# The last norm and residual of a two-block transformer kernel, moved to token rows

## The chip, the cores and the metric

The kernel runs on one core of one Trainium2 chip. The metric is device time in microseconds (us): 2765.14 is the median of three runs before the change (2763.76 to 2766.41). The profile is of one more execution, which took 2757.4 us.

## The reference, cut to what matters

One sequence of 256 tokens with 2048 channels, all in float32. Two layers of a first block (gated convolution, differential attention, attention over a memory) are followed by a second block (window attention, a gated linear attention, a feed-forward part with a causal convolution). The second block ends so:

```python
mod = c_act @ w_mod[l] + b_mod[l]
sh1, sc1, g1, sh2, sc2, g2 = jnp.split(mod, 6, axis=-1)
...
h = _rms_norm(x, ffn_norm_pre[l]) * (1.0 + sc2[:, None]) + sh2[:, None]
y = _conv_ffn(h, w_up[l], conv_w[l], conv_b[l], w_down[l])
x = x + g2[:, None] * _rms_norm(y, ffn_norm_post[l])
```

`_rms_norm(y, w)` is y times 1/sqrt(mean of y squared over the 2048 channels + 1e-6), times w. So each token has one factor, and each channel has one gain, g2 times w. The change concerns the last line alone, and the time at which the last sixteenth of `mod` is made.

## The kernel before, in words

Activations lie with channels on the 128 partitions: X and Y are 16 tiles of 128 channels by 256 tokens. Every large product is a stage: weights in units of 512 KB (4 by 128 input channels, 256 output channels, float32), and a pair is two output tiles. SP loads a unit into one of five slots (RAW). ACT rounds it to WH (L433), DVE takes the rest WL = RAW - WH (L442), and PE multiplies WH with the high and low half of the activations (L393, 512 columns) and WL with the high half (L395, 256 columns). WH and WL are rings of four units: at step w ACT and DVE prepare unit w + 4 after PE has finished unit w. A unit has eight pairs of products. After the last unit of a pair, ACT copies the high half out (HIGH, L509) and DVE adds (L543, and L554 for Y).

All orders are written out by hand. Each engine walks the same stages and steps and does extra work at chosen steps; `(j, q)` is unit q of pair j. SP issues loads in one fixed order, each when the load five places ahead has been used; a load is a weight unit or a row block of w_mod (a modulation step, 512 KB, multiplied and added into MODACC by DVE at L1588). Sixteen steps make one of twelve blocks; two units behind the last step of a block PE sums its columns (L1599, `pe_modulation`) and one unit later DVE adds the bias (L1615) and, behind blocks 3, 5, 9 and 11, derives a gain (L1629). MOD_STEPS says at which units of which stages the steps stand.

The feed-forward part has four stages: up0 (24 pairs of four units), down0 (8 pairs of 6), up1 (20 of 4), down1 (8 of 5, 40 units). In an up-stage DVE also does the gate convolution at q = 2 (L565 to L570) and the value convolution, product and split at the end of the pair. In down1 the pairs add to Y; ACT squares finished chunks of four tiles (`act_squares`, L680), DVE adds the four square tiles to one (`dve_presum`, L664 and L666) and PE multiplies that with a matrix of ones (`presummed_sums`, L672), so that the sum over channels stands on all partitions. The last chunk is not presummed (`chunk_sums`, L649).

After down1: ACT makes 1/sqrt by Ln and Exp over 128x256 (L688, L689). DVE scales each Y tile by gain and factor and adds a chunk of four to X (`dve_post_norm`, L1479 and L1484). PE transposes chunk by chunk into PSUM (SC and OU in turn, `pe_end`, L1743), eight 128x128 transposes each. ACT (chunks 0, 2, L1839) and DVE (1, 3, L1751) copy them to TOKENS, and SP stores all 2 MB by one DMA (L361) when all four are copied.

## Time and profile before

| what | us |
|---|---|
| median of 3 runs | 2765.14 (2763.76 to 2766.41) |
| the profiled execution | 2757.4 |
| its span | 2755.5 |
| PE busy (matmul) | 2635.5 |
| DVE busy | 1972.4 |
| ACT busy | 1314.8 |
| last product of down1 ends, in the span | 2726.38 |
| store issued | 2748.68 |

The span goes from the first to the last event of the execution; the profiled execution's own time is 1.9 us more. Times in the timelines are us from the span's start. A matmul record's end is modelled, so records overlap; what an inserted instruction costs PE is read from the starts of the products around it. PE is in order, as is every engine: an instruction that waits holds up all behind it.

### The profile page before, as it was taken

What the parts mean: (1) busy time and instruction counts of PE and PEld (TensorE: products, weight loads), DVE (VectorE), ACT (ScalarE), POOL (GpSimd) and SP (SyncE); (2) the same over time, 40 slices, a digit from 0 to 9 for tenths busy, and PEclk for the clock granted to TensorE, in tenths of its full rate; (3) what the DMA queues carried; (4) which work ended last, traced back from release to release, by engine and by line L of the source; (5) the groups of instructions that cost most, each with busy time, mean ns of one, the idle gap of its engine ahead of it and who ended that gap; (6) DMA issues with size and microseconds to landing.
All of it is one profiled execution on the core that took longest, in us unless ns stands there. A gap on an engine that the chain in (4) does not pass through costs nothing.

```text
span 2755.5 us, 37486 instructions
## 1 busy us (share of the span) xinstructions
PE 2635.5 (96%) x14929; PEld 2266.8 (82%) x14929; DVE 1972.4 (72%) x2602; ACT 1314.8 (48%) x1744; POOL 11.6 (0%) x63
## 2 busy tenths in 40 slices
PE   6999999999999988999989999999799999999997
PEld 6888888788888877888878888888588888888886
DVE  4787676777776667665666676886688886788864
ACT  5554555444455545344444555444444443444442
POOL 0000000000000100000000000000000000000000
PEclk9999999999999998999999999999899999999998
DMA  5688554678755465855446688887366669866662
GB/s 194 190 260 266 154 159 145 200 237 270 245 157 158 142 208 182 267 153 153 137 153 214 214 258 269 271 271 248 90 187 187 184 205 297 269 192 190 192 214 84
DMA packets 570759, 555.73 MB, mean 202 GB/s; under 512 B 18231, under 2 KB 545226, under 8 KB 569818
## 3 DMA queue, kind: packets, MB, share of 16 engines
q1 hardware_dynamic: 570586, 553.34, 64.9%
q8 instruction: 118, 1.93, 0.3%
q14 instruction: 55, 0.45, 0.0%
HBM read 551.18 MB, written 2.10 MB: 201 GB/s over the span
## 4 chain that ended last, share of the span: by engine, by line
PE 82%; DVE 10%; ACT 5%; issue 2%; SPq 0%; DMA 0%; POOL 0%; ACTq 0%; DVEq 0%; POOLq 0%
PE ACC L393 50%; PE ACC L395 25%; DVE WL L442 2%; ACT WH L433 2%; PE OU L881 1%; ACT PROB L906 1%; PE SC L649 1%; DVE PROB L936 1%; PE OU L1599 1%; PE SC L860 1%; DVE MX L939 1%; PE SC L889 1%; DVE MODACC L1588 0%; PE SC L848 0%; DVE Y L1479 0%
## 5 line engine op out<-in xcount | busy, mean ns | idle before, releaser
L393 PE MATMUL ACC<-XH,WH 128*128 128x512 f32 x6096 | 2181.0, 402 | 48.8 <-issue 22.0
L395 PE MATMUL ACC<-XH,WL 128*128 128x256 f32 x6096 | 1710.6, 281 | 0.0
L433 ACT ACTIVATE WH<-RAW 128x1024 fp32r<-128x1024 f32 x852 | 900.0, 1058 | 1255.0 <-PE ACC L395 1224.8
L442 DVE TENSOR_TENSOR WL<-RAW,WH 128x1024 fp32r<-128x1024 f32 x852 | 1035.3, 1220 | 642.8 <-ACT WH L433 639.9
L393 PEld LDWEIGHTS ACC<-XH,WH 128*128 128x128 f32 x6096 | 1152.0, 189 | 337.1 <-issue 43.7
L395 PEld LDWEIGHTS ACC<-XH,WL 128*128 128x128 f32 x6096 | 1157.9, 190 | 5.4 <-issue 3.8
L393 PE MATMUL ACC<-AH,WH 128*128 128x512 f32 x704 | 247.0, 396 | 0.0
L1588 DVE SCALAR_TENSOR_TENSOR MODACC<-RAWMOD,CACT,MODACC 128x1024 f32<-128x1024 f32 x180 | 230.2, 1279 | 0.6 <-DMA RAWMOD<-in_w_mod 0.4
L395 PE MATMUL ACC<-AH,WL 128*128 128x256 f32 x704 | 196.3, 279 | 0.0
L393 PEld LDWEIGHTS ACC<-AH,WH 128*128 128x128 f32 x704 | 132.1, 188 | 31.4
L395 PEld LDWEIGHTS ACC<-AH,WL 128*128 128x128 f32 x704 | 132.6, 188 | 0.1
L509 ACT ACTIVATE HIGH<-ACC 128x512 f32<-128x512 f32 (+1 forms) x211 | 113.1, 536 | 10.2 <-PE ACC L395 10.2
L529 DVE TENSOR_TENSOR PR<-ACC,HIGH 128x512 f32<-128x512 f32 x64 | 43.7, 683 | 2.3 <-ACT HIGH L509 2.3
L570 DVE SCALAR_TENSOR_TENSOR CV<-U,PARAM,CV 128x256 f32<-128x256 f32 x88 | 42.7, 485 | 3.1
L568 DVE SCALAR_TENSOR_TENSOR CV<-U,PARAM,CV 128x256 f32<-128x256 f32 x88 | 42.6, 484 | 3.1
L906 ACT ACTIVATE PROB<-PROB,NM 128x256 f32<-128x256 f32 x80 | 39.8, 498 | 6.0 <-DVE NM L945 4.6
L531 DVE TENSOR_TENSOR PR<-PR,RSTD 128x512 f32<-128x512 f32 x56 | 38.7, 692 | 1.9
L566 DVE TENSOR_SCALAR CV<-U,PARAM 128x256 f32<-128x256 f32 x88 | 36.4, 413 | 3.2
L565 DVE TENSOR_TENSOR U<-ACC,HIGH 128x256 f32<-128x256 f32 x88 | 36.7, 418 | 0.6 <-ACT HIGH L509 0.6
L649 PE MATMUL SC<-PR,ONES 128*128 128x256 f32 x64 | 20.4, 484 | 17.0 <-ACT PR L680 17.0
L534 DVE TENSOR_TENSOR PR<-ACC,HIGH 128x512 f32<-128x512 f32 x46 | 31.4, 684 | 4.2 <-ACT HIGH L509 4.2
L543 DVE TENSOR_TENSOR SUM<-ACC,HIGH 128x512 f32<-128x512 f32 x40 | 27.3, 683 | 9.6 <-ACT HIGH L509 9.6
(256 smaller groups left out, 1237.8 us busy)
## 6 DMA issues: line engine op xcount, KB each, us to landing
RAW<-in_w_in SPq DMA_DIRECT2D x408, 512.0 KB, 4.5
RAWMOD<-in_w_mod SPq DMA_DIRECT2D x192, 512.0 KB, 4.6
RAW<-in_w_up SPq DMA_DIRECT2D x176, 512.0 KB, 4.6
RAW<-in_w_out SPq DMA_DIRECT2D x96, 512.0 KB, 4.7
RAW<-in_w_down SPq DMA_DIRECT2D x88, 512.0 KB, 4.3
RAW<-in_w_mem_kv SPq DMA_DIRECT2D x32, 512.0 KB, 4.5
RAW<-in_w_branch_gla SPq DMA_DIRECT2D x32, 512.0 KB, 4.8
RAW<-in_w_branch_attn SPq DMA_DIRECT2D x16, 512.0 KB, 5.0
```

Source lines behind the costliest of these rows:

```text
L393: pe.matmul(bank, k.WH[:, w % RING, kc, cols], x, start=tile == 0, stop=False)
L395: mm = pe.matmul(bank[:, 0:T], k.WL[:, w % RING, kc, cols], x[:, 0:T], start=False, stop=tile == tiles - 1)
L433: act.activation(k.WH[:, slot, :, 0:width], k.RAW[:, r % RAWS, :, 0:width], ACT.Copy).then_inc(k.hi_ready, 1)
L442: dve.tensor_tensor(k.WL[:, slot, :, 0:width], k.RAW[:, k.plan.unit_load[unit] % RAWS, :, 0:width], k.WH[:, slot, :, 0:width].bitcast(F32) ...
L509: act.activation(k.HIGH[:, first:stage.tiles], k.ACC[:, bank + first:bank + stage.tiles, T:2 * T], ACT.Copy).then_inc(k.high_ready, 1)
L529: chain.link(dve.tensor_tensor(dst, low, high, ALU.add))
L531: dve.tensor_tensor(dst, dst, rstd_of(k, stage.rstd).rearrange("p (a t) -> p a t", a=1).broadcast_to([P, 2, T]), ALU.mult).then_inc(k.evac ...
L568: chain.link(dve.scalar_tensor_tensor(out=cv, in0=u[:, 1:1 + T], scalar=column(taps[1]), in1=cv, op0=ALU.mult, op1=ALU.add))
L570: dve.scalar_tensor_tensor(out=cv, in0=u[:, 0:T], scalar=column(taps[0]), in1=cv, op0=ALU.mult, op1=ALU.add).then_inc(done, 1)
L649: mm = pe.matmul(sums_of(k, n), k.ONES[:, :], squares_of(k, n, c)[:, f, :], start=c + f == 0, stop=c + f == 6)
L906: last = act.activation(k.PROB[:, g, :], source, ACT.Exp, bias=k.NM[:, g:g + 1], scale=scale, accum_out=k.SM[:, g:g + 1])
L1588: dve.scalar_tensor_tensor(out=k.MODACC[:, :], in0=raw, scalar=c, in1=k.MODACC[:, :], op0=ALU.mult, op1=ALU.add).then_inc(k.mod_used, 1)
```

## The change

- Column sums are taken with the squares as the stationary operand and one column of ones as the moving one: the result, 128 tokens by 1, stands with tokens on partitions, one column for each block of 128 tokens (`pe_last_sums`). Chunks 0 to 2 are presummed as before; tiles 12 to 15 are summed singly.
- ACT scales Y by the channel gain in the stage (`act_last_scale`), chunk by chunk, and tiles 12, 13 and 14, 15 apart. The gain must be ready then: the last four modulation steps go from down1 to up1, to its units 10, 30, 50 and 70.
- PE transposes X (four chunks, after units (0,0) and (0,3) of down1) and the scaled Y (chunks 0 to 2 after units (3,1), (5,1), (7,3), chunk 3 at the end). ACT and DVE copy X's transposed chunks to XT, ACT copies Y's chunk 0 to YT; Y's chunks 1 to 3 stay in PSUM.
- At the end DVE does eight operations: transposed Y times the token's factor, plus XT, into TOKENS (`dve_end`). After every two, SP stores a chunk of 512 columns (2 KB rows).

```diff
@@ -26,7 +26,7 @@
 MOD_STEPS = [
     ("mem1", 6), ("qkv0", 20), ("out0", 16), ("qkv1", 20), ("out1", 12), ("q_a", 8), ("kv_a", 4),
     ("og", (3, 6, 7, 9, 12)), ("g_a", (3, 4, 6, 7, 8, 9, 11, 12)), ("g_b", 16), ("branch_a", 8),
-    ("branch_b", 16), ("mix_out", 8), ("down0", 28), ("down1", 4),
+    ("branch_b", 16), ("mix_out", 8), ("down0", 28), ("up1", 4),
 ]
 UK = 4
 LAM_INIT = [0.8 - 0.6 * float(np.exp(-0.3 * l)) for l in range(DEPTH)]
...
@@ -356,11 +356,12 @@
             sp.wait_ge(k.trig_ready, 1)
             sp.dma_start(k.WUP[:, :], d["w_gk_up_2"][0]).then_inc(k.wup_landed, 16)
         load(r)
-    sp.wait_ge(k.out_ready, 2)
-    sp.wait_ge(k.out_ready_dve, 2)
-    sp.dma_start(k.out[0].rearrange("(r p) n -> p r n", p=P),
-                 k.TOKENS[0][:, :, :]).then_inc(k.stored, 16)
-    sp.wait_ge(k.stored, 16)
+    for r in range(4):
+        cols = slice(4 * P * r, 4 * P * (r + 1))
+        sp.wait_ge(k.out_ready, r + 1)
+        sp.dma_start(k.out[0].rearrange("(r p) n -> p r n", p=P)[:, :, cols],
+                     k.TOKENS0[:, :, cols]).then_inc(k.stored, 16)
+    sp.wait_ge(k.stored, 64)
...
@@ -412,6 +413,8 @@
                     pe.wait_ge(k.mk_ready, 2)
                 if stage.name == "out1" and (i, w) == (1, 7):
                     pe_rotary(pe, k)
+                if stage.name == "down1":
+                    pe_last_steps(pe, k, stage, i * stage.body + b, q)
                 if stage.norm is not None and b % 2 == 1 and q == 1 and i * stage.body + b > 1:
                     presummed_sums(pe, k, stage.norm, (i * stage.body + b) // 2 - 1)
                 if stage.sums_last is not None and w == 1 and i == 0:
...
@@ -1622,7 +1629,10 @@
     mods = k.MODS[:, part * KT:(part + 1) * KT]
     n, gain = {1: (0, "mix_norm_pre_2"), 2: (1, "mix_norm_post_2"), 4: (2, "ffn_norm_pre_2"),
                5: (3, "ffn_norm_post_2")}[part]
-    if part in (1, 4):
+    if part == 5:
+        dve.tensor_tensor(k.DERIVED[:, n, :], mods, k.params(gain, KT),
+                          ALU.mult).then_inc(k.gains_ready, 1)
+    elif part in (1, 4):
         chain.link(dve.scalar_tensor_tensor(out=k.DERIVED[:, n, :], in0=mods, scalar=1.0,
                                             in1=k.params(gain, KT), op0=ALU.add, op1=ALU.mult))
     else:
...
@@ -1731,24 +1741,154 @@
     act.preload_act_table_set("natural_log_exp_and_others")
 
 
+def last_target(k, r):
+
+    if r < 2:
+        return (k.SC, k.OU)[r]
+    bank = 2 * ((k.plan.s["down1"].pair0 + r) % 2)
+    return k.ACC[:, bank:bank + 2]
+
+
+def last_sums(k):
+
+    return k.SC[:, 0, 0:2]
+
+
+def pe_turn_out(pe, k, source, r, done):
+    target = last_target(k, r)
+    for f in range(4):
+        for b in range(2):
+            mm = pe.transpose(target[:, b, f * P:f * P + P], source[:, 4 * r + f, b * P:b * P + P],
+                              k.IDENT[:, :])
+    mm.then_inc(done, 1)
+
+
+def pe_last_sums(pe, k, tile, last=False):
+    for b in range(2):
+        mm = pe.matmul(last_sums(k)[:, b:b + 1], k.LSQ[:, tile, b * P:b * P + P], k.ONES[:, 0:1],
+                       start=tile == 0 and b == 0, stop=last and b == 1)
+    return mm
+
+
+def pe_last_steps(pe, k, stage, j, q):
+
+    if j == 0 and q in (0, 3):
+        for r in (q // 3 * 2, q // 3 * 2 + 1):
+            target = k.SC if r % 2 == 0 else k.OU
+            if r >= 2:
+                pe.wait_ge(k.copied_x_act if r == 2 else k.copied_x_dve, 1)
+            for f in range(4):
+                for b in range(2):
+                    mm = pe.transpose(target[:, b, f * P:f * P + P],
+                                      k.X[:, 4 * r + f, b * P:b * P + P], k.IDENT[:, :])
+            mm.then_inc(k.turned_x, 1)
+    elif (j, q) == (3, 1):
+        pe.wait_ge(k.copied_x_act, 2)
+        pe.wait_ge(k.last_scaled, 1)
+        pe_turn_out(pe, k, k.Y, 0, k.turned_out)
+    elif (j, q) == (5, 1):
+        pe.wait_ge(k.copied_first, 1)
+        pe.wait_ge(k.copied_x_dve, 2)
+        for c in range(2):
+            pe.wait_ge(k.last_presummed, c + 1)
+            pe_last_sums(pe, k, 4 * c)
+        pe.wait_ge(k.last_scaled, 2)
+        pe_turn_out(pe, k, k.Y, 1, k.turned_out)
+    elif (j, q) == (7, 3):
+        pe.wait_ge(k.last_presummed, 3)
+        pe_last_sums(pe, k, 8)
+        pe.wait_ge(k.last_scaled, 3)
+        pe.wait_ge(k.evacuated, stage.pair0 + 7)
+        pe_turn_out(pe, k, k.Y, 2, k.turned_out)
+    elif (j, q) == (7, 4):
+        pe.wait_ge(k.last_squared, 4)
+        for tile in (12, 13):
+            pe_last_sums(pe, k, tile)
+
+
 def pe_end(pe, k):
 
+    pe.wait_ge(k.last_squared, 5)
+    pe_last_sums(pe, k, 14)
+    pe_last_sums(pe, k, 15, last=True).then_inc(k.last_summed, 1)
+    pe.wait_ge(k.last_scaled, 5)
+    pe_turn_out(pe, k, k.Y, 3, k.turned_out)
+
+
+def act_last_tiles(act, k, stage, first, count, pairs):
+
+    act.wait_ge(k.evacuated, stage.pair0 + pairs)
+    act.activation(k.LSQ[:, first:first + count, :], k.Y[:, first:first + count, :],
+                   ACT.Square).then_inc(k.last_squared, 1)
+
+
+def act_last_scale(act, k, first, count, squared):
+
+    act.wait_ge(k.gains_ready, 1)
+    act.wait_ge(k.last_squared, squared)
+    for f in range(first, first + count):
+        last = act.activation(k.Y[:, f, :], k.Y[:, f, :], ACT.Copy, scale=k.DERIVED[:, 3, f:f + 1])
+    last.then_inc(k.last_scaled, 1)
+
+
+def act_last_steps(act, k, stage, j, q):
+
+    if (j, q) in ((0, 1), (1, 1)):
+        act.wait_ge(k.turned_x, 2 * j + 1)
+        act.activation(k.XT[:, :, 8 * P * j:8 * P * j + 4 * P], k.SC[:, :, :],
+                       ACT.Copy).then_inc(k.copied_x_act, 1)
+    elif j in (2, 4, 6) and q == 2:
+        act_last_tiles(act, k, stage, 2 * j - 4, 4, j)
+    elif j in (2, 4, 6) and q == 3:
+        act_last_scale(act, k, 2 * j - 4, 4, j // 2)
+    elif (j, q) == (3, 2):
+        act.wait_ge(k.turned_out, 1)
+        act.activation(k.YT[:, :, :], k.SC[:, :, :], ACT.Copy).then_inc(k.copied_first, 1)
+    elif (j, q) == (7, 2):
+        act_last_tiles(act, k, stage, 12, 2, 7)
+    elif (j, q) == (7, 3):
+        act_last_scale(act, k, 12, 2, 4)
+
+
+def act_end(act, k, stage, chain):
+
+    act_last_tiles(act, k, stage, 14, 2, 8)
+    act_last_scale(act, k, 14, 2, 5)
+    act.wait_ge(k.last_summed, 1)
+    chain.link(act.activation(k.RT[:, 0:2], last_sums(k), ACT.Ln, scale=1.0 / D,
+                              bias=k.EPS[:, 0:1]))
+    act.activation(k.RT[:, 0:2], k.RT[:, 0:2], ACT.Exp, scale=-0.5).then_inc(k.last_rstd, 1)
+
+
+def dve_last_steps(dve, k, j, q, chain):
+
+    if (j, q) in ((0, 2), (1, 2)):
+        dve.wait_ge(k.turned_x, 2 * j + 2)
+        dve.tensor_copy(k.XT[:, :, 8 * P * j + 4 * P:8 * P * j + 8 * P],
+                        k.OU[:, :, :]).then_inc(k.copied_x_dve, 1)
+    elif j in (2, 4, 6) and q == 3:
+        squares = k.LSQ[:, 2 * j - 4:2 * j, :]
+        dve.wait_ge(k.last_squared, j // 2)
+        chain.link(dve.tensor_tensor(squares[:, 0:2, :], squares[:, 0:2, :], squares[:, 2:4, :],
+                                     ALU.add))
+        dve.tensor_tensor(squares[:, 0, :], squares[:, 0, :], squares[:, 1, :],
+                          ALU.add).then_inc(k.last_presummed, 1)
+
+
+def dve_end(dve, k):
+
+    dve.wait_ge(k.copied_x_act, 2)
+    dve.wait_ge(k.copied_first, 1)
+    dve.wait_ge(k.last_rstd, 1)
     for r in range(4):
-        pe.wait_ge(k.x_updated, 4 + r + 1)
-        target = k.SC if r % 2 == 0 else k.OU
-        if r >= 2:
-            pe.wait_ge(k.out_ready if r % 2 == 0 else k.out_ready_dve, 1)
-        for f in range(4):
-            for b in range(2):
-                mm = pe.transpose(target[:, b, f * P:f * P + P],
-                                  k.X[:, 4 * r + f, b * P:b * P + P], k.IDENT[:, :])
-        mm.then_inc(k.turned_out, 1)
-
-
-def copy_out(engine, k, r, copy, sem):
-    target = k.SC if r % 2 == 0 else k.OU
-    engine.wait_ge(k.turned_out, r + 1)
-    copy(k.TOKENS[0][:, :, 4 * P * r:4 * P * (r + 1)], target[:, :, :]).then_inc(sem, 1)
+        source = k.YT if r == 0 else last_target(k, r)
+        dve.wait_ge(k.turned_out, r + 1)
+        for b in range(2):
+            cols = slice(4 * P * r, 4 * P * (r + 1))
+            last = dve.scalar_tensor_tensor(out=k.TOKENS0[:, b, cols], in0=source[:, b, :],
+                                            scalar=k.RT[:, b:b + 1], in1=k.XT[:, b, cols],
+                                            op0=ALU.mult, op1=ALU.add)
+        last.then_inc(k.out_ready, 1)
 
 
 
...
@@ -1834,9 +1974,7 @@
         products(name)
     tables()
     products("down1")
-    act_rstd(act, k, 6, chain)
-    for r in (0, 2):
-        copy_out(act, k, r, lambda out, in_: act.activation(out, in_, ACT.Copy), k.out_ready)
+    act_end(act, k, s["down1"], chain)
 
 
 def program_vector(dve, k):
@@ -1878,9 +2016,7 @@
     chain.link(dve.memset(k.U[:, :, 0:2], 0.0))
     for name in ("up0", "down0", "up1", "down1"):
         products(name)
-    dve_post_norm(dve, k, 6, 3, chain)
-    for r in (1, 3):
-        copy_out(dve, k, r, dve.tensor_copy, k.out_ready_dve)
+    dve_end(dve, k)
 
 
 ROW_LOADS = len(PARAM_ROWS) + 2
```

## Rows read from the trace of the kernel before

**Rows 1.** the page, busy time (us, share of the span, instructions) of each engine
```profile
PE 2635.5 (96%) x14929; PEld 2266.8 (82%) x14929; DVE 1972.4 (72%) x2602; ACT 1314.8 (48%) x1744; POOL 11.6 (0%) x63
```

**Rows 2.** busy by stretch: PE, PEld, DVE, ACT, POOL, then granted clock, DMA share, GB/s
```profile
2390.00:2610.00 220.00, 220.00 (x1271) 192.38 (x1271) 180.71 (x290) 103.65 (x139) 0.00 (x0) 1.00 0.68 195
2650.00:2700.00 50.00, 50.00 (x293) 43.84 (x292) 29.24 (x32) 21.06 (x23) 0.00 (x0) 1.00 0.61 198
2729.60:2731.70 2.10, 1.99 (x8) 1.44 (x8) 0.00 (x0) 0.02 (x2) 0.00 (x0) 1.00 0.00 0
2741.00:2743.50 2.50, 1.97 (x8) 1.57 (x8) 2.46 (x6) 0.18 (x1) 0.00 (x0) 0.50 0.00 0
```

**Rows 3.** the chain of waits behind the last product: start us, us, what
```profile
2726.25 0.13 PE ACC L395
...
2726.47 0.61 ACT HIGH L509
...
2727.10 0.70 DVE SUM L543
...
2728.55 1.06 ACT PR L680
...
2729.66 2.01 PE SC L649 x8
```

**Rows 4.** DMA: timeline of SP; issues (KB each, us to landing); landings of down1's loads
```profile
2748.68 0.39 SPq L361 DMA_DIRECT2D out_x<-TOKENS  x1
...
out_x<-TOKENS SPq DMA_DIRECT2D x1, 2048.0 KB, 6.4
...
RAW<-in_w_up SPq DMA_DIRECT2D x176, 512.0 KB, 4.6
...
DMA to landing us min/median/max: 3.1/3.7/5.2
```

**Rows 5.** timeline of PE around transposes between products: start us, us, what
```profile
1321.42 0.28 PE L395 MATMUL ACC<-XH,WL 128*128 128x256 f32 x1
...
1321.78 0.28 PE L395 MATMUL ACC<-XH,WL 128*128 128x256 f32 x1
1322.15 1.09 PE L860 MATMUL SC<-IDENT,PROB 128*128 128x128 f32 x8
1323.08 0.38 PE L864 MATMUL OU<-IDENT,VS 128*128 128x128 f32 x2
...
1323.54 0.27 PE L395 MATMUL ACC<-XH,WL 128*128 128x256 f32 x1
```

**Rows 6.** timeline of PE around one modulation block's column sums
```profile
2667.60 0.28 PE L395 MATMUL ACC<-AH,WL 128*128 128x256 f32 x1
2667.72 1.84 PE L1599 MATMUL OU<-ONES,MODACC 128*128 128x1 f32 x16
...
2669.74 0.28 PE L395 MATMUL ACC<-AH,WL 128*128 128x256 f32 x1
```

**Rows 7.** timeline of PE around one presummed sum in down1
```profile
2689.16 0.28 PE L395 MATMUL ACC<-AH,WL 128*128 128x256 f32 x1
...
2689.94 0.28 PE L395 MATMUL ACC<-AH,WL 128*128 128x256 f32 x1
```

**Rows 8.** timeline of PE, one group of output transposes in the tail
```profile
2741.31 1.97 PE L1743 MATMUL SC<-IDENT,X 128*128 128x128 f32 x8 [0.87 <-DVE X L1484]
```

**Rows 9.** groups by line and shape: count, busy us, mean ns, idle before
```profile
L1479 DVE SCALAR_TENSOR_TENSOR Y<-Y,DERIVED,RSTD 128x256 f32<-128x256 f32 x32 | 13.3, 477 | 10.0 <-ACT RSTD L689 10.0
...
L910 ACT ACTIVATE ES<-NM,SINKS 128x2 f32<-128x2 f32 x16 | 3.7, 280 | 0.0
```

**Rows 10.** timeline of ACT and DVE: a gate in up1, a modulation step
```profile
2576.01 1.06 ACT L433 ACTIVATE WH<-RAW 128x1024 fp32r<-128x1024 f32 x1 [1.44 <-PE ACC L395]
...
2579.68 0.48 DVE L570 SCALAR_TENSOR_TENSOR CV<-U,PARAM,CV 128x256 f32<-128x256 f32 x1
...
2622.62 1.28 DVE L1588 SCALAR_TENSOR_TENSOR MODACC<-RAWMOD,CACT,MODACC 128x1024 f32<-128x1024 f32 x1
```

More of the change, by code:

```diff
@@ L195, in make_plan @@
                        n // UK, 8, 2 if half == 0 else 4, None, "to_y" if half == 0 else "add_y",
-                       0, norm=6 if half else None))
+                       0))
         first += n
@@ L225, in place_modulation @@
             continue
-        length = stage.pairs * stage.per_pair // (2 if name in ("mix_out", "down1") else 1)
+        length = stage.pairs * stage.per_pair // (2 if name == "mix_out" else 1)
         units += [stage.unit0 + (2 * j + 1) * length // (2 * steps) for j in range(steps)]
@@ L501, in turn @@
                     act_rotary(act, k)
+                if stage.name == "down1":
+                    act_last_steps(act, k, stage, i * stage.body + b, q)
                 if last and b == stage.body - 1 and q < stage.inside and stage.then:
@@ L615, in turn @@
                     dve_angles(dve, k, chain)
+                if stage.name == "down1":
+                    dve_last_steps(dve, k, i * stage.body + b, q, chain)
                 for n in k.plan.mod_steps.get(unit, ()):
@@ L629, in squares_of @@
 def squares_of(k, n, c):
-    first = {1: 24, 6: 40}.get(n, SQUARES) + 4 * c
+    first = (24 if n == 1 else SQUARES) + 4 * c
     return k.PR[:, first:first + 4, :]
@@ L1982, in make_semaphores @@
     k.out_ready = semaphore("out_ready")
-    k.out_ready_dve = semaphore("out_ready_dve")
+    k.gains_ready = semaphore("gains_ready")
+    k.turned_x = semaphore("turned_x")
+    k.copied_x_act = semaphore("copied_x_act")
+    k.copied_x_dve = semaphore("copied_x_dve")
+    k.copied_first = semaphore("copied_first")
+    k.last_squared = semaphore("last_squared")
+    k.last_presummed = semaphore("last_presummed")
+    k.last_scaled = semaphore("last_scaled")
+    k.last_summed = semaphore("last_summed")
+    k.last_rstd = semaphore("last_rstd")
     k.pool_step = semaphore("pool_step")
@@ L2007, in place_buffers @@
     k.X = Region(16 * size).put("X", [P, KT, T])
-    k.XH = Region(32 * size).put("XH", [P, KT, 2 * T], F32R)
+    xh = Region(32 * size)
+    k.XH = xh.put("XH", [P, KT, 2 * T], F32R)
+    k.XT = xh.put("XT", [P, 2, D])
+    k.YT = xh.put("YT", [P, 2, 4 * P], tile=16)
     raw = Region(4 * RAWS * size)
@@ L2015, in place_buffers @@
     k.PR = pr.put("PR", [P, IN_T, T])
+    k.LSQ = pr.put("LSQ", [P, KT, T], tile=40)
     k.AH = pr.put("AH", [P, FF_HALF[0], 2 * T], F32R)
@@ L2096, in place_buffers @@
     k.ES = small("ES", [P, 4])
+    k.RT = small("RT", [P, 4])
     k.LAMS = small("LAMS", [P, 4])
```

## The prediction

> **What bounds the kernel now.** I read the page first: matrix multiplies keep PE busy for 2635.5 us of a 2755.5 us span [rows 1]. Then the busy time by stretch: in the last up-projection (up1) and in the last stage (down1) PE is busy without a gap at the full granted clock, while DVE has 82% and 58% of those stretches [rows 2]. So in these two stages each PE microsecond counts in full, and DVE and ACT work counts only if it comes late. Third, the chain of waits from the last product on [rows 3]: the last matmul ends at 2726.38, and 29.1 us follow in which nothing overlaps a product. It is evacuation (to 2728.53), a square of four tiles (1.06), eight sum instructions on PE (2.01), Ln and Exp, then DVE alone: four times four scalings (32 of the form took 13.3 us, 0.42 each [rows 9]) and one add, a copy, the last eight transposes and a last copy. The store is issued at 2748.68 and lands 6.4 us later [rows 4], and the span ends 0.4 us later. This tail is what the change rearranges; the rest of the kernel stays as it is but for four modulation steps.
>
> **The change, the tail.** Everything is counted from the profiled execution: 2757.4 us, span 2755.5. The runs' median is 2765.14, 7.7 above it; I carry the difference over to the median. Evacuation is the same, to 2728.53. Then:
> - Square of two tiles, 128x512. The ACT operation on 512 elements that the chain shows took 0.61 [rows 3]: to 2729.16, and 0.04 to PE.
> - Column sums of tiles 14 and 15: two tiles by two token blocks, each a 128x1 product in two instructions, eight in all. Sixteen of that form took 1.84 [rows 6]. Eight take about 1.0, a little over half, since the drain of the last one stays. PE had the full clock at this same distance behind the stage, and half of it twelve us later [rows 2], so I take that price: 2730.2. At half the clock it would be 0.8 more.
> - Beside it ACT scales tiles 14 and 15 by the gain (two of about 0.45): 2729.16 to about 2730.1, just hidden.
> - Ln and Exp now on 128x2. The nearest row is 128x2 at 0.28 [rows 9]: 0.56 and gaps of 0.02 to 0.03, DVE starts at 2730.87.
> - DVE: eight operations of 128x512, product by the token's scalar plus X. A two-operand 128x512 from PSUM took 0.70 [rows 3]; back to back the engine saves some 0.06 of each (32 scalings: 13.3 us together, 0.416 each, against a single duration of 0.477 [rows 9]). 8 x 0.64 + 0.06 = 5.2: to 2736.07. All transposes are ready by then: those of chunks 0 to 2 are done in the stage, and chunk 3's, eight of at most 0.25 behind the sums [rows 8], end by 2732.3, before DVE reaches that chunk (2734.7).
> - The last store is 512 KB, issued 0.1 later, 2736.17. No 512 KB store is in the trace. The loads of that size in down1 land in 3.1 us at least, 3.7 in the middle and 5.2 at most [rows 4]; I take 3.4, since the first three stores leave 1.3 us apart and 2 MB needs at most 6.4, 1.6 each: they hardly queue. It lands at 2739.6; the span ends 0.4 later, 2740.0.
> - The tail is 13.6 instead of 29.1: **15.5 us gone**. Bounds: 17.0 (store 2.4, halfway between a quarter of the 2 MB store's time and the shortest load; DVE at 0.58, the saving taken twice) and 12.5 (sums 0.8 more, DVE at 0.70 each without a saving, the longest load's 5.2 for the landing).
>
> **The Trainium skill on that store.** "DMA: Bandwidth & Descriptors", section "Anatomy of one DMA", has a fixed part of about 2.0 us on each DMA, mostly the confirmation of the last byte, beside bytes over 436 GB/s; its section "Bandwidth" asks for at least 1 MiB per DMA. By the formula a 512 KB store would take 3.2 us, near the loads' rows, and the sum would be 0.2 less. By the size rule four small stores speak against the change; that is the third rival below.
>
> **The change, what PE pays inside the stage.** PE is in order and has no gap in down1, so all it gets extra is paid. Two neighbouring WL products start 0.36 us apart (0.35 in the mean) [rows 5]. With ten transposes between them they start 1.76 apart: 1.41 for ten, of which some 0.24 is entry and exit, 0.117 each. So eight cost 1.18 and sixteen 2.1.
> - X: 16 transposes after unit (0,0), 16 after (0,3): 2.1 + 2.3 (its two halves have a wait between them).
> - Scaled Y: 8 after (3,1): 1.2. After (5,1) eight sum instructions and 8 transposes: 16 mixed ones, at [rows 6] (2.14 - 0.35 = 1.79 for sixteen) and the above 2.1 in all. After (7,3) four and 8: 1.65.
> - Sums of tiles 12 and 13 come after the last unit, under the evacuation: nothing.
> - Removed: three presummed sums of 128x256. The WL products around one start 0.78 apart [rows 7]: 0.43 each, 1.3.
> - Sum: 9.35 - 1.3 = **8.05 us added**. Bounds: 6.5 (56 transposes at 0.116, the eight of [rows 5] from the first to what follows) to 13.8 (each at the 0.246 of the tail's transposes, 1.97 for eight [rows 8]; the small sums cancel what is removed).
>
> Waits added on PE, behind which the next products and so the ring of split weights queue: (0,3) waits for ACT's and DVE's copies of the first two X chunks. DVE gets to its copy after WL of unit (0,2), that is 1.1 + 1.2 + 1.2 = 3.5 us after PE ends that unit; PE comes to the second half of its transposes 2.8 + 1.0 = 3.8 after it. Just hidden. All other waits are on ACT or DVE steps at least two units (5.5 us) earlier. ACT gets four scalings (some 1.8 us) in units where it had about 1.7 idle each; units behind have the rest. Nothing there, up to 0.5 in the bound. DVE loses in down1 four modulation steps (1.28 each [rows 10]) and gets two copies (1.22 each): less than before.
>
> **The change, the four modulation steps moved to up1.** Units 10, 30, 50 and 70 of 80, all on q = 2, where DVE also has the gate convolution. There DVE ends the gate 4.1 us after PE's unit (2576.01 to 2580.16 [rows 10]); with 1.28 more it is 5.4. PE asks for the last step two units later, at 5.5: hidden by a hair, at most 0.3. DVE's four units and two convolutions take 82% of a pair of 11.1 us [rows 2]; 1.28 fits into the 2 us that are left. PE's sixteen small products move with it, 1.79 in either stage: no change. SP's queue: four 512 KB loads move from down1, ahead of which nothing changes, into up1, where the DMA engines are busy 0.68 of the time [rows 2] and a load lands in 4.6 [rows 4]. A step holds one of five load slots until DVE has used it, 5.4 us after its unit; the weight load behind it then lands 4.6 later (10.0) and ACT needs it 13.9 after the unit. Covered with 3.9 us to spare.
>
> **Sum.** -15.5 + 8.05 = -7.4 us: 2757.7 for the median, 2750.0 for the profiled execution.
>
> **The rivals.**
> - PE pays double. A group of transposes does not overlap its neighbours as in [rows 5] but goes at 0.246 each [rows 8]: 56 x 0.246 = 13.8, net -1.7, 2763.4. For it: this is the very form with X as source. Against: those rows are at half the clock, and down1 has the full one [rows 2].
> - The stores go one behind another. Each costs a whole issue to landing, 3.4 us as above, from the first issue at 2732.3 on: 2745.9, span end 2746.3, 6.3 later than forecast, net -1.1, 2764.0. For it: the 2 MB store in one piece took less than four short loads in a row (6.4 against 12.4 [rows 4]). The size rule of the Trainium skill ("DMA: Bandwidth & Descriptors", "Bandwidth") speaks the same way. Against: loads of the same size, issued 2.8 apart, land after 3.7 at the median and overlap.
> - Slower: the load ring in up1. Place: the fifth load behind each moved step, on SP's queue. If DVE reaches the step later than I have it and the landing goes to 6 us or more, ACT waits for weights and PE stands. It decides from 3.9 us of delay; the sum turns slower by 0.2% at 3.3 us for each of four steps. With a whole landing of 4.6 lost at each, +18.4 - 7.4 = +11.0, 2776.1. For it: up1 has the busiest DVE. Against: no load is waited for in up1 before, and the steps are 20 units apart.
>
> **How the numbers follow.** Forecast case 0.74, PE double 0.12, stores in line 0.08, slower 0.06. What a measurement of this kernel can tell from no change is about 0.2%, 5.5 us. Of the forecast case (-4.5 to -11) 0.66 lies beyond 5.5 and 0.08 within; the second and third are both within. So faster 0.66, same 0.28, slower 0.06. Bounds of tail and PE together give -10.5 to +1.3, 2754.6 to 2766.4; with the runs' own spread of 1.3 to either side, the range that leaves out 2 in 10 goes from 2753.5 to 2763.5, which takes in the double price on PE and leaves the stores in line and the slower case out.
>
> **What will show it.** Stage down1 longer by about 8 us (last product at some 2734.5); down1 products still without a gap; the span from the last product to the end 13.6; eight DVE operations at about 0.64 pace; last store landing about 3.4 after issue; up1 no longer than before but for the 1.8 us of sums that leave down1. Wrong: transposes in the stage above 0.2 each, ACT waiting for a load in up1, PE waiting at (0,3), or a last landing over 5 us.

## The result and the profile after

The changed kernel takes 2751.61 us in the median of six runs (2745.12 to 2753.18), beside 2762.46 for six runs of the kernel before on the same occasions. The ratio is 0.9961 (0.9945 to 0.9977), that is 10.8 us less (6.4 to 15.2). I had forecast 2757.7 with a range of 2753.5 to 2763.5: the direction came, the time lies 1.9 us under the range. The profiled execution tells something else again: it took 2752.18 us with a span of 2750.5, only 5.0 less than the span before. So there are two questions: do the parts of the sum hold, and why do the runs and the profile not say the same?

The chain of waits of the changed kernel, from its last product on (start us, us, what), answers to [rows 3]:

```profile
2736.92 0.13 PE ACC L396
...
2737.14 0.61 ACT HIGH L514
...
2737.77 0.70 DVE SUM L548
...
2738.49 0.70 DVE Y L559
...
2739.22 0.64 ACT LSQ L1821
...
2739.90 1.07 PE SC L1768 x8
...
2740.99 0.27 ACT RT L1858
...
2741.28 0.21 ACT RT L1860
...
2741.69 1.42 DVE TOKENS L1888 x2
...
2743.77 3.29 DVE TOKENS L1888 x5
```

Its store, first SP's timeline and then the DMA issues (KB each, us to landing), answers to [rows 4]:

```profile
2743.13 4.33 SPq L362 DMA_DIRECT2D out_x<-TOKENS  x4
```

```profile
out_x<-TOKENS SPq DMA_DIRECT2D x4, 512.0 KB, 2.9
```

The last product ends at 2737.05, the last store is issued some 10 us later, and the span ends at 2750.5. The tail is 13.45 us; before it was 29.1. That is the 15.5 us of the forecast to within 0.2. But the last product itself ends 10.67 later than before (2726.38), where I had 8.05. Busy times of up1 and down1, as in [rows 2] (PE, PEld, DVE, ACT, POOL, clock, DMA share, GB/s), still show PE without a gap:

```profile
2390.00:2610.00 220.00, 220.00 (x1274) 192.33 (x1274) 184.33 (x293) 103.02 (x137) 0.00 (x0) 1.00 0.72 205
2650.00:2700.00 50.00, 50.00 (x297) 43.91 (x297) 29.29 (x30) 26.07 (x33) 0.00 (x0) 1.00 0.57 188
```

To see where the 10.67 us arise I took, in each trace, the time at which PE ends the first unit of a stage (it is when ACT starts to round the unit four places on). From 2392.97 before to 2395.75 after, 2.78 us have gone by at the head of up1 already: in out0, qkv1 and g_a, 1.1 to 1.4 each, and less elsewhere, all in stages whose instructions the change leaves as they are. Up1 adds 2.33 and down1 5.56. These two make 7.9, against a forecast of 8.05. The two sums thus came as forecast, -15.65 + 7.9 = -7.8, though not every term in them did; the profile shows 2.8 less because of stages that the change does not touch.

### The profile page after: what moved, and what is told of

It is laid out like the page before. It is cut to its first block, busy times and chain, and to the rows that moved or that the text cites. A ratio compares the mean times of both kernels' runs of the same rounds, so it can differ in the third digit from the quotient of the medians.

```text
span 2750.5 us, 37593 instructions
## 1 busy us (share of the span) xinstructions
PE 2640.2 (96%) x14975; PEld 2271.2 (83%) x14975; DVE 1967.0 (72%) x2590; ACT 1321.9 (48%) x1762; POOL 11.6 (0%) x63
## 4 chain that ended last, share of the span: by engine, by line
PE 84%; DVE 9%; ACT 4%; issue 2%; SPq 0%; DMA 0%; DVEq 0%; POOL 0%; ACTq 0%; POOLq 0%
PE ACC L394 51%; PE ACC L396 26%; DVE WL L445 2%; ACT WH L436 2%; PE OU L888 1%; ACT PROB L913 1%; PE OU L1606 1%; PE SC L656 1%; PE SC L867 1%; PE SC L896 1%; PE SC L855 1%; DVE PROB L943 1%; DVE MODACC L1595 0%; DVE MX L946 0%; DVE PROB L972 0%
```

## What PE pays in the stage

Timeline of PE in the changed kernel, the groups after (0,0) and (3,1) of down1, with a WL product on either side (start us, us, what):

```profile
2619.67 0.28 PE L396 MATMUL ACC<-AH,WL 128*128 128x256 f32 x1
2619.79 1.03 PE L1782 MATMUL SC<-IDENT,X 128*128 128x128 f32 x8
2620.66 1.04 PE L1782 MATMUL OU<-IDENT,X 128*128 128x128 f32 x8
...
2621.76 0.28 PE L396 MATMUL ACC<-AH,WL 128*128 128x256 f32 x1
...
2668.41 0.28 PE L396 MATMUL ACC<-AH,WL 128*128 128x256 f32 x1
2668.53 1.04 PE L1761 MATMUL SC<-IDENT,Y 128*128 128x128 f32 x8
...
2669.64 0.27 PE L396 MATMUL ACC<-AH,WL 128*128 128x256 f32 x1
```

Sixteen transposes put 2.09 us between two WL products instead of 0.35, so they cost 1.74; eight cost 0.88. By [rows 5] I had 2.1 and 1.18: there the first transpose started 0.37 behind the WL product, here 0.12. I had taken the difference for the entry into a group of transposes. The weight load of that first transpose (PEld) shows in the kernel before that it was a wait for DVE, which was still writing the tile to be transposed:

```profile
1322.15 0.86 PEld L860 LDWEIGHTS SC<-IDENT,PROB 128*128 128x128 f32 x8 [0.42 <-DVE PROB L965]
```

So no entry has to be paid where nothing is waited for. The five groups cost 1.74 + 1.93 + 0.88 + 1.73 + 1.28 = 7.6, not 9.35. The second X group is 0.2 dearer than the first: it has the only wait of PE in the stage (0.2 us for DVE's copy), which I had called just hidden.

What brought the sum back near 8.05 was a cost I did not know. Between the groups, neighbouring WL products follow each other at one of two paces. The mean of 16 successive distances in ns, worked out from the starts in the traces; in brackets where something stands between two products, and their distance in us:

```
before, down1:      346.7 ... 346.6 [2658.8 0.79] 346.6 346.7 [2667.6 2.14] 352.9 353.7 353.4 352.3 [2689.2 0.78] 347.0 ... [2717.3 0.79] 346.7 346.6
after, down1:       353.3 [2619.7 2.1] 346.9 346.7 [2629.7 2.28] 353.2 353.6 353.5 352.9 353.6 353.5 352.3 [2668.4 1.22] 346.6 ... 346.6 [2697.0 2.07] 353.2 353.6 353.5 352.9 353.6 353.3 [2732.7 1.62] 353.0
```

The two paces are 346.7 and 353.3 ns. Within a stretch the pace does not change; it changes, if at all, where something stands in between. A unit (8 products of either kind) costs 0.053 us more at the slow pace. Down1 of the kernel before had 56 of its 320 WL products at it (0.4 us), the changed one some 215 (1.4 us). The last units of up1 behind the moved sums went slow too in this trace (0.3 to 0.4 us). The rest of up1's 2.33 is the sums, 1.8, which left down1 for it as forecast, and 0.2: they took 2.35 between products instead of 2.14, so PE waited for the last step ("at most 0.3").

## Experiments

**The changed kernel again, and the kernel before again.** The first two runs ask whether untouched stages scatter.

> The changed kernel once more, unchanged. The changed kernel's profile was 5.0 us shorter in span than the one before, the runs 10.8 us (6.4 to 15.2) in the median. Theory A (a stage that the change does not touch takes another 1 us or so in each execution, and these stages made the profile before of one execution 2.8 us too short against it; the change itself is worth the sum of its parts, 7.9 us more on PE and 15.65 less behind it): the ratio comes to 0.9972 (-7.8 us), inside 0.9955 to 0.9990; in this profile down1 and the tail repeat to 0.3 us (tail 13.4 to 13.7), while untouched stages differ by 1 us or more each from both profiles. Rival B (the change gives more in unprofiled executions than a profile shows): the ratio stays at 0.9961 or under.

> The kernel before, run as if it were a changed one. Theory A: ratio 1.000 within 0.0015; its profile has a tail of 29.1 and down1 as before to 0.3 us, but untouched stages (out0, qkv1, g_a, the second branch) that differ by 1 us or so from the first profile, in either direction, and the whole span moves by 3 us or more. Rival: spans repeat to 1 us, and the extra 2.8 us of the changed kernel ahead of up1 are its own.

The changed kernel gave 0.9955 (0.9939 to 0.9972), in a median of 2749.76; the kernel before against itself 1.0000 (0.9987 to 1.0012), with single runs from 2751.8 to 2767.8. The profiled execution of the changed kernel took 2739.05 us, 13 less than its first, and all of it ahead of the tail: its last product ended at 2723.94, its span at 2737.3, a tail of 13.36. From the end of its first unit to that of its 36th down1 took 103.87 (first profile 103.98); up1 took 224.5 (224.8), as its end ran at the fast pace here. Up0 took 266.6 instead of 271.7 and down0 134.9 instead of 136.4: both ran wholly at 346.7, where the first two profiles had up0 and most of down0 at 353.3. So theory A's "stages that the change does not touch" holds, and the pace is its main carrier: 6.6 us in these two stages alone. On the ratio, -12.4 us (-7.7 to -16.8) leans to rival B; -7.8 is just inside.

The second profile of the kernel before had a span of 2759.9, 4.4 more than the first: 2.8 ahead of the last product, from stages that differ by up to 2 us in either direction, with up0 at the slow pace both times. The other 1.6 are a second source, in the tail where I had expected none. Its chain of waits:

```profile
2729.06 0.13 PE ACC L395
...
2731.35 1.06 ACT PR L680
...
2732.46 3.60 PE SC L649 x8
```

and the busy time of two stretches, the second of which is that of the sums (PE, PEld, DVE, ACT, POOL, then the granted clock):

```profile
2731.00:2734.00 3.00, 1.54 (x4) 1.27 (x5) 0.32 (x1) 1.06 (x1) 0.00 (x0) 0.72 0.00 0
2732.40:2736.10 3.70, 3.59 (x8) 2.52 (x8) 0.00 (x0) 0.02 (x2) 0.00 (x0) 0.55 0.00 0
```

The eight sum instructions took 3.60 us, in [rows 3] 2.01. The clock granted in their stretch is 0.55 in the mean, so nine tenths of it were at 1.2 GHz; in [rows 2] it was 1.00. The tail is 30.7 instead of 29.1. Before the sums PE stands idle for 3.3 us. The Trainium skill ("TensorE: Matmul & The Clock Gate", section "What's actually happening") says that the monitor's window runs free of the kernel, so that the moment of a change shifts from run to run. The traces agree in this: the same code with the same 3.3 us of idle PE took 2.0 or 3.6 us.

**The moved steps alone.** In the kernel before, two lines (the second has no effect once down1 has no steps):

```diff
-    ("branch_b", 16), ("mix_out", 8), ("down0", 28), ("down1", 4),
+    ("branch_b", 16), ("mix_out", 8), ("down0", 28), ("up1", 4),
...
-        length = stage.pairs * stage.per_pair // (2 if name in ("mix_out", "down1") else 1)
+        length = stage.pairs * stage.per_pair // (2 if name == "mix_out" else 1)
```

> The kernel before with one part of the change alone: the last four modulation steps in up1 instead of down1. Forecast's accounting: the 1.8 us of sums move from down1 to up1 and nothing else changes, ratio 1.000. In the changed kernel up1 took 2.33 us more, half a us above the sums. If that half comes from PE waiting for the last step two units later, a gap shows on PE ahead of the sums here too, 0.3 to 0.6. Rival: up1's DVE or its load queue is short of time with the four steps, and up1 grows by more than 3 us, with a wait of ACT for a load.

Ratio 0.9992 (0.9976 to 1.0007), as forecast. Up1 took 224.5 instead of 222.5 and down1 97.6 instead of 99.7: the sums' 2 us changed stage. The 0.2 us of PE's wait is there again. ACT waited for one load in up1 (its waits in the stretch 2390:2620):

```profile
ACT WH L433 <- DMA RAW<-in_w_up: 1.8, 1, 1.8
```

It is the load of the third unit, ahead of the first moved step. The changed kernel has it too (2.0), and the kernel before as well (1.7), which the prediction had read as "no load is waited for in up1 before". PE does not stand for it. No load behind a moved step was waited for, so the rival "the load ring in up1" falls.

**Without the transposes of X.** The copies of ACT and DVE go with them, and the last operations add X as it lies, so the result is not the reference's.

```diff
-    if j == 0 and q in (0, 3):
-        ... (32 transposes of X)
...
-                                            scalar=k.RT[:, b:b + 1], in1=k.XT[:, b, cols],
+                                            scalar=k.RT[:, b:b + 1], in1=k.X[:, 4 * r + 2 * b:4 * r + 2 * b + 2, :].rearrange("p a t -> p (a t)"),
```

> The changed kernel without the transposes of X in down1 and without their copies; the last eight operations add untransposed X, so the residual is left in the wrong layout. Prices the 32 transposes: by the changed kernel's profile the two groups take 2.09 - 0.35 and 2.28 - 0.35, 3.7 us together; so down1 is 3.7 shorter, the tail is the same to 0.2. If the two copies (1.0 on ACT, 1.2 on DVE, twice each) also hold PE up anywhere, it is more than 4.5. If the pace of products (0.351 between neighbours in down1 against 0.348 before) comes from the copies' traffic, it returns to 0.348 here and down1 is another 1 us shorter.

From the end of its first unit to that of its 36th down1 took 99.51, where the changed kernel took 103.98 and 103.87: 4.4 less. The groups themselves make 3.7. The remaining 0.7 is pace: with nothing left between (0,0) and (3,1) the products stayed at 346.7 up to the group at (5,1), and behind it they went at 353.3 as in both profiles of the changed kernel. So the copies hold up nothing beyond the 0.2 at (0,3), and it is not their traffic that sets the pace either, since behind (5,1) there is none of it. The tail was 13.8, 0.4 more: its sums took 1.60 instead of 1.07, by the clock. The timed ratio, 0.9953 (0.9933 to 0.9972), cannot tell 4.4 us from none.

**An unread product to change the pace.** `pe_spare` is ones times a tile of X (128x256, two instructions); what it writes is read by nobody.

```diff
+                if stage.name == "up0" and (i, w) == (0, 5):
+                    pe_spare(pe, k, k.SC[:, 0, 0:T])
```

> The kernel before with one product more, which nothing reads: ones times a tile of X (128x256, two instructions), after the sixth unit of up0. Six profiles so far show that WL products follow each other at one of two paces, 346.7 or 353.3 ns, that the pace changes only where something stands between products, and that one such ones-product left the fast pace behind in 54 of 57 places. Up0 and most of down0 ran at the slow pace in five of the six profiles (408.1 us together) and fast in one (401.5). Theory P (pace is set by what stands between products, and explains the scatter of executions and the 1.5 us of the changed kernel's down1): up0 and down0 come to 402 us here, the ratio to 0.9975 to 0.9985. Rival: the pace of up0 comes from something outside PE (DMA, memory), and the product only costs its 0.43: ratio 1.000.

> The changed kernel with three such unread products: in up0, after (2,0) of down1 and after the group at (5,1). Theory P: up0 and down0 402 us; down1's products at 346.7 except the 24 units' worth between (0,3) and (2,0) and those behind (7,3), so down1 is about 0.5 shorter in spite of two more products (0.9); against the changed kernel -6, ratio to the kernel before 0.9935 to 0.995. Rival: down1 stays at 353 in both stretches, and all three only cost 1.3 us.

Timeline of PE in the first of the two, around the product in up0:

```profile
1997.31 0.28 PE L395 MATMUL ACC<-XH,WL 128*128 128x256 f32 x1
1997.42 0.59 PE L428 MATMUL SC<-X,ONES 128*128 128x256 f32 x2
...
1998.09 0.28 PE L395 MATMUL ACC<-XH,WL 128*128 128x256 f32 x1
```

The product costs 0.43 and turns 353.7 ns ahead of it into 346.7 behind it. Stage lengths in us, from the end of the first unit of each to that of the next and for down1 to that of its 36th of 40 (the fast pace in up0 is at 267, the slow one at 272):

```
                         up0     down0   up1     down1
before                   271.8   136.4   222.5    99.7
before_again             271.4   136.4   222.5    99.4
steps_only               271.9   136.4   224.5    97.6
four_stores              271.6   136.4   222.5    99.4
busy_wait                271.5   137.5   226.7   100.7
spare_before             267.7   136.0   226.6   100.7
after                    271.7   136.4   224.8   104.0
after_again              266.6   134.9   224.5   103.9
one_store                266.7   136.0   228.2   103.7
eight_stores             271.8   137.5   228.6   103.8
pool_and_eight           271.9   137.5   228.6   103.8
spare_after              267.1   136.0   228.6   104.5
spare_all                267.2   135.3   225.3   105.0
```

Theory P stands in its first half: in the three kernels with the product, up0 ran fast; of the eleven traces without it (no_x_turns, 271.5, is the eleventh), two did. In spare_after, though, up0 was fast ahead of the product already (346.6), so only two of the three show it turn the pace. Two more are the products after (2,0) of down1, in spare_after and spare_all: 353.3 ahead of each, 346.7 behind. The second half falls. A modulation block's sums left the fast pace behind in 77 and the slow one in 69 of 146 places of all fourteen traces, and in both kernels with the product in up0, up1 was among the slow ones, and took back 4 us. The ratios say the same: 1.0007 (0.9995 to 1.0019) for the kernel before with the product, 0.9966 (0.9956 to 0.9977) for the changed one. Nor does the product always help: after (2,0) of down1 it left the fast pace, behind the group at (5,1) the slow one, and over all traces the two-instruction sum over a presummed tile (SC<-PR,ONES), which has the same form, had the fast pace behind it in 124 of 130 places (34 of them slow before). The form alone does not decide: another product of it (SC<-OSQ,ONES), with 1.8 us between the products around it, left the slow pace in 19 of 56. What inside PE or ahead of it sets the pace I can't tell from these records.

**Four stores, or one.**

```diff
+    for r in range(4):
+        cols = slice(4 * P * r, 4 * P * (r + 1))
+        sp.wait_ge(k.out_ready if r % 2 == 0 else k.out_ready_dve, r // 2 + 1)
+        sp.dma_start(... [:, :, cols], k.TOKENS0[:, :, cols]).then_inc(k.stored, 16)
```

> The kernel before with one part alone: four stores of a chunk each, every one issued when its chunk is copied. In the changed kernel the last 512 KB store landed 2.9 us after its issue, the single one of 2 MB in 6.4. The last copy stays where it is, so the tail is 29.1 - 3.5 = 25.6 us, ratio 0.9987. If the store's part is what hides in the 15.65 us of the tail's gain as the prediction's sum has it (6.4 - 3.4 = 3.0), it is 3.0 to 3.5.

> The changed kernel with the single 2 MB store at the end. The forecast's accounting: the last DVE operation stays at some 10 us behind the last product, the store lands 6.4 after its issue instead of 2.9: tail 13.45 + 3.5 = 17.0 us, 3.5 more than the changed kernel. Rival (bytes decide, since the four stores overlap and 2 MB take 5.5 us in either form): the gain of four stores is only the time by which the first ones start early, 4 us, less their own starts; then it is under 3.

The stores of the kernel before with four, and of the changed one with one (KB each, us to landing):

```profile
out_x<-TOKENS SPq DMA_DIRECT2D x4, 512.0 KB, 2.8
```

```profile
out_x<-TOKENS SPq DMA_DIRECT2D x1, 2048.0 KB, 6.4
```

With four stores in the kernel before, each lands 2.8 us (median) after its issue, the last one too. The tail was 27.15, of which its sums took 3.79, 1.8 above [rows 3] by the clock: 25.4 with that taken off, so the four stores give 3.7 us. Ratio 0.9990 (0.9977 to 1.0003). In the changed kernel the one store landed in 6.4 again, and the tail was 17.7; its sums took 1.88 instead of 1.07, which leaves 16.9, 3.45 more than with four. Ratio 0.9978 (0.9965 to 0.9991). Both hit the 3.5, and the rival, bytes alone, falls. The share of the stores in the tail's 15.65 is thus 3.5, and 12.1 is the computation.

**PE kept busy ahead of the sums.**

```diff
+    if stage.name == "down1":
+        for n in range(7):
+            pe.matmul(k.OU[:, 1, 0:T], k.ONES[:, :], k.X[:, 0, :], start=True, stop=True)
```

> The kernel before with seven unread products (ones times a tile of X, 128x256, 0.43 us each, 3.0 in all) on PE between the last product and the last sums, where PE otherwise waits 3.3 us. In five profiles with the tail of before the eight sum instructions took 2.0, 3.6, 2.0, 3.2 and 3.8 us, the long ones where the granted clock fell to half ahead of or inside them. Theory C (the idle PE loses the clock in part of the executions, and the changed kernel's tail, whose sums are a column each and which has eight of them ahead of the wait, loses 0 to 0.8 by the same, so the change gives 0.5 to 1 us more in the mean than one profile of before shows): the sums take 2.0 here, the granted clock falls only behind them, tail 29.1, ratio 0.9995. Rival: the clock falls at the same time anyway, whatever PE does, and the sums are 3.2 or more in this execution too.

PE's timeline and the granted clock of the stretch (1.00 behind the six busy times):

```profile
2734.24 1.99 PE L652 MATMUL SC<-PR,ONES 128*128 128x256 f32 x8 [0.27 <-ACT PR L683]
```

```profile
2734.00:2736.20 2.20, 1.96 (x8) 1.44 (x8) 0.00 (x0) 0.18 (x1) 0.00 (x0) 1.00 0.00 0
```

The sums took 2.0 us at the full clock and the tail was 29.1, as theory C has it. It is one execution, and without the filling two of five took 2.0 as well, so it supports C and does not prove it. In time nothing shows: 1.0008 (0.9992 to 1.0025), since the profiled 0.5 to 1 us would be lost in it and up1 ran slow.

**Smaller stores, and POOL.** Eight stores of 256 KB; then chunk 2 scaled by ACT and added by POOL as well:

```diff
+            dve.scalar_tensor_tensor(out=k.TOKENS0[:, b, cols], ...).then_inc(k.out_ready, 1)
...
+        pool.tensor_tensor(k.TOKENS0[:, b, cols], k.YS[:, b, :], k.XT[:, b, cols],
+                           ALU.add).then_inc(k.out_ready_pool, 1)
```

> The changed kernel with eight stores of 256 KB, one behind each of the last eight DVE operations, instead of four. Four against one gave 3.5 us. If what counts at the end is the bytes of the last piece (512 KB in 1.4 us at 380 GB/s), the last landing comes 0.5 to 0.7 after the four stores' one: tail 12.8. If each store has a fixed part that does not overlap, or SP's issue (0.39 each) gets in the way, no gain or a loss.

> As eight_stores, and chunk 2 is scaled by ACT out of PSUM (two of about 0.6) and added to X by POOL, so that DVE has six of the last operations instead of eight. DVE's last one ends 1.3 us earlier if POOL, which works from SBUF beside it, takes under 1.4 us for each 128x512 add and does not slow DVE; then the tail is 11.5. If POOL's add takes 2 us or more, or holds DVE up, the last store waits for POOL and the tail is 13.4 or longer.

```profile
out_x<-TOKENS SPq DMA_DIRECT2D x8, 256.0 KB, 3.3
```

```profile
DMA to landing us min/median/max: 2.5/3.3/3.9
```

A 256 KB store lands 3.3 us after its issue in the median, later than one of 512 KB; the first landed in 2.5, the last, with others ahead of it, in 3.9. The tail was 15.1, or 14.3 with the sums' 0.8 of clock taken off (1.88 us instead of 1.07, at the clock of the first line below): 0.85 longer than with four, not 0.6 shorter. The second line is the stretch in which the eight stores move, the third that of the four in the changed kernel (the last two figures are DMA share and GB/s):

```profile
2743.70:2745.60 1.90, 1.89 (x9) 1.89 (x10) 0.00 (x0) 0.91 (x2) 0.00 (x0) 0.50 0.00 0
...
2748.00:2755.00 7.00, 0.00 (x0) 0.00 (x0) 3.67 (x6) 0.00 (x0) 0.00 (x0) 0.50 1.01 297
```

```profile
2744.00:2749.70 5.70, 0.00 (x0) 0.00 (x0) 3.06 (x5) 0.00 (x0) 0.00 (x0) 0.50 0.98 368
```

The DMA engines are as busy with either size but move 297 GB/s with eight stores and 368 with four. The Trainium skill ("DMA: Bandwidth & Descriptors", "Anatomy of one DMA" and "Bandwidth") gives a DMA a fixed part, fitted there to DMAs that GpSimd issues, where SP issues these, and asks for large ones. The traces agree with the wish for large ones at eight pieces; at four the start of the first stores under the computation is worth more. Timed, 0.9962 (0.9947 to 0.9976), no different from the changed kernel.

POOL made it worse. Timelines of DVE and POOL in that kernel:

```profile
2746.62 2.49 DVE L1897 SCALAR_TENSOR_TENSOR TOKENS<-YT,RT,XT 128x512 f32<-128x512 f32 x2 [3.32 <-ACT RT L1864]
2749.03 1.40 DVE L1897 SCALAR_TENSOR_TENSOR TOKENS<-OU,RT,XT 128x512 f32<-128x512 f32 x2
```

```profile
2747.30 2.94 POOL L1908 TENSOR_TENSOR TOKENS<-YS,XT 128x512 f32<-128x512 f32 x2 [1785.40 <-ACT YS L1868]
```

The two operations of DVE's first pair, each by itself:

```profile
2746.62 0.75 DVE L1897 SCALAR_TENSOR_TENSOR TOKENS<-YT,RT,XT 128x512 f32<-128x512 f32 x1 [3.32 <-ACT RT L1864]
...
2747.29 1.82 DVE L1897 SCALAR_TENSOR_TENSOR TOKENS<-YT,RT,XT 128x512 f32<-128x512 f32 x1
```

POOL's two adds took 2.94 us (1.27 and 1.72), and DVE's pair with both tensors in SBUF 2.49 instead of 1.42. The pair's first operation, beside ACT's scaling alone, took its usual 0.75. The second, which began with POOL's first add, took 1.82: it ended 0.55 behind that add, as if it had stood until then. The pair that reads PSUM and one SBUF tensor kept 1.40 though POOL was still at work. spare_all, with the same tail, repeats it (1.81). DVE ended at 2751.75, 10.6 us behind the last product; with the sums' 0.8 taken off that is 9.8, 0.2 earlier than with eight operations instead of 1.3. The last store was issued 0.6 later still, behind seven others some 0.5 apart, and took 4.6 to land. Tail 16.2, ratio 0.9977 (0.9961 to 0.9993).

**All of it, with the product at every doubtful place.**

```diff
+                unit = stage.unit0 + i * stage.units + w
+                if (stage.name == "up0" and (i, w) == (0, 5)
+                        or stage.name in ("down0", "up1") and unit in k.plan.mod_sums):
+                    pe_spare(pe, k, k.SC[:, 0, 0:T])
```

> pool_and_eight with the unread product after every place of up0, down0, up1 and, but for the last, down1 that can leave PE at the slow pace of 353.3 ns: the sixth unit of up0, each modulation block's sums in down0 and up1, and down1's (2,0) and (5,1). In spare_before and spare_after the product in up0 gave 4.5 to 5 us in up0 and down0 and up1 then ran slow (226.6 to 228.6 instead of 222.5 to 224.5), so nothing was left. Theory P: here up0, down0 and up1 together take 402 + 225 + 1.3 us, against 408 + 225 or 403 + 228, so the ratio is 0.001 to 0.002 under pool_and_eight's and the executions scatter less. Rival: the pace after each such product is chance too, and the products only cost their 2.6 us.

Up0, down0 and up1 together took 627.8 us, the forecast's 628.3 to half a us; the kernel before took 630.7 and the changed one 633.0, and pool_and_eight 637.9. The ratio is 0.9949 (0.9930 to 0.9968), its median of 2747.39 the lowest of all, with runs from 2742.0 to 2751.1. The tail is 15.4, 2 us longer than the changed kernel's, so the changed kernel with these products and its own four stores should be better still; that one was not run. The interval overlaps the changed kernel's (0.9945 to 0.9977), so it is not shown to beat it. In up1 the product after the sums left the slow pace, in down0 the fast one.

## Why the prediction missed

By its own steps, from the tail on:

- **Tail 13.6, found 13.45** (13.36 and 13.4 in two more traces, 13.8 in no_x_turns, where the clock fell within the sums). The terms: square 0.61, found 0.64; sums 1.0, found 1.07 at the full clock, and 0.8 more at the half, which is the bound I gave and which one_store and eight_stores then showed; Ln and Exp 0.56, found 0.48 with a longer gap to DVE (0.2); eight operations 5.2, found 5.37 (0.66 pace); store 3.4, found 2.9.
- **PE 8.05, found 7.9**, but from two errors that cancel: groups 7.6 instead of 9.35, and 1.4 for the pace (1.0 more in down1, 0.4 in up1, of which after_again had only the first), which the prediction does not have, with 0.2 of waiting in up1. The presummed sums (1.3) and the modulation sums (1.8 moved) came as stated. The term that was mis-sized is the price of a group: what I read from [rows 5] as entry and exit, 0.24 us, was PE waiting for DVE there.
- **Waits**: all hidden but 0.2 us at (0,3) and 0.2 ahead of the moved sums, the two that I had called just hidden and hidden by a hair.
- **Rivals**: PE at the double price, no (0.11 each and not 0.25, the full clock held). Stores in line, no (the four issues are 1.3 apart and each lands in 2.9 to 3.1). The formula of the Trainium skill ("DMA: Bandwidth & Descriptors", "Anatomy of one DMA") gave an estimate of 3.2 for a landing; it is fitted there to DMAs that GpSimd issues, not SP. Loads in up1, no.
- **The step that failed** is the first: "I carry the difference over to the median". 7.7 us between one profiled execution and the median of three runs was taken for a constant of the kernel. It is scatter: the same difference is -0.6 for the changed kernel (2752.18 and 2751.61) and 10.7 for after_again (2739.05 and 2749.76), the kernel's own runs go from 2748 to 2771, and by the paces and the tail's clock an execution is some us faster or slower as a whole. The median before was 2762.46 with three more runs, 2.7 us under the 2765.14 I built on, and 2760.03, 2759.13 and 2760.48 in the later comparisons. With 2762.46 the forecast would have been 2755.1, and the measured time 3.5 under it. So 2.7 of the 6.1 us by which the time fell short of the forecast are the baseline.
- **Those 3.5 us.** The parts make -7.8 by the first two profiles. Six traces with the old tail have 29.1 (three times, one of them with PE kept busy), 30.3, 30.7 and 30.9 (four_stores' with 3.7 put back), so that without the filled one its mean is 30.0, not 29.1; the new one loses 0 to 0.8 by the same cause. That makes the change worth 8.3 in the mean, 0.9 more than forecast. The runs say 10.8 (6.4 to 15.2) and 12.4 (7.7 to 16.8). The parts lie inside both intervals, but on the same side of both; taken together, the 12 runs of the changed kernel lie 10.6 (7.9 to 13.3) under the 42 of the kernel before on those two occasions, in the mean. Whether up to 3 us more come from a fast pace that the changed kernel meets more often stays open. Of the traces of up1 and down1 none points that way. Up0 was fast in two of the six traces of the changed kernel and its variants without the product, and in none of the five of the kernel before: too few to tell from chance, but it is where to look.
- The range was too narrow for a baseline with a spread of this size: a median of three runs that scatter by 4 to 5 us is itself uncertain by some 3, and I had allowed the 1.3 that those three happened to show. Even against the better baseline the measured 10.8 lies 0.3 beyond my bound for the parts, 10.5.

## What to carry to other kernels

What stands behind the last product is paid in full and what stands beside products only by its PE time: 56 transposes and their sums cost 6 us of a full PE and took 12 off a tail in which PE, ACT and DVE waited for one another. Price an inserted group by the distance of the products around it, but look at what else is in that distance, a wait above all; and before a difference of few us between profiles is explained, compare the stages that the change does not touch, and take the baseline from more than three runs.

## What the runs showed of the hardware

- Products of a full PE keep one of two paces, 346.7 or 353.3 ns for a pair, over hundreds of us, at a granted clock of 1.00 in both. It can change where other instructions stand in between, and only there; 1.9% of a stage hang on it (271.8 or 266.6 us for up0).
- An idle PE of 3.3 us lost its clock in some executions and kept it in others: eight sums took 2.0 to 3.8 us.
- A ones column as the moving operand instead of 256 columns brings eight sum instructions from 2.01 to 1.07 us, and Ln and Exp, on 2 columns instead of 256, from 0.48 and 0.42 to 0.27 and 0.21.
- A store of 2 MB lands in 6.4 us, 512 KB in 2.9, 256 KB in 2.5 as the first of eight and 3.9 as the last (297 GB/s, with four of 512 KB 368).
- POOL's 128x512 add took 1.27 us and held up for as long the DVE operation with two SBUF inputs that began with it, 1.82 instead of 0.75, and not one with a PSUM input (0.74).
